# Adding v's bias in TensorE as three bf16 rows, and gelu of the last v tile ahead of the first tile's silu

## The diff under test

The bias is split into three bf16 rows (high, middle and low part), which VectorE computes during the convolution and puts on partitions 0, 32 and 64 of a zeroed tile. Each group of v gets a ninth matmul, ones times this tile over 96 partitions. The f32 tile `gz` and VectorE's add go; gelu reads PSUM and frees the bank. In ScalarE's list `ln_apply(0)` goes behind `ln_moments(1)` and `gelu_v(3)`; in VectorE's list `ln_scale(0)` goes behind `variance(1)` and `v_rows(3)`.

```diff
 # TensorE
     def v(t):
...
-            group(b, n, b.f32(), [(k.hnT1[:, q, at:at + 128], k.w_uv[:, q, 512:1024]) for q in range(8)])
+            group(b, n, b.f32(), [(k.ones_b[0:96, :], k.brow[0:96, :])]
+                  + [(k.hnT1[:, q, at:at + 128], k.w_uv[:, q, 512:1024]) for q in range(8)])
...
             pe.wait_ge(k.ld_win["uv"], 16)
+            pe.wait_ge(k.bias.sem, k.bias.count("low"))
             v(0)
 # ScalarE
     def gelu_v(t):
         for s in range(4):
-            out(k.r1, "v", t, s)
+            b = full(k.r1, "v", t, s)
...
-            i = act.activation(out=k.gv_t[:, 4 * (t % 2) + s, :], in_=k.gz[s % 2][:], func=AF.Gelu_apprx_tanh)
-            i.then_inc(k.gv.sem, k.gv.hit(t, s))
+            i = act.activation(out=k.gv_t[:, 4 * (t % 2) + s, :], in_=b.f32(), func=AF.Gelu_apprx_tanh)
+            i.then_inc(b.out, 1)
...
     gelu_u(2)
-    ln_apply(0)
     ln_moments(1)
     gelu_v(3)
+    ln_apply(0)
     rstd_v(3)
 # VectorE
+    def bias_rows():
+
+        dve.wait_ge(k.ld_bv, 16)
+        dve.wait_ge(k.stat.sem, k.stat.count("halo"))
+        dve.memset(k.brow[:], 0.0).then_inc(k.bias.sem, k.bias.hit("zero"))
+        dve.wait_ge(k.bias.sem, k.bias.count("zero"))
+        for j, nm in enumerate(("high", "middle")):
+            p = slice(32 * j, 32 * j + 1)
+            dve.tensor_copy(out=k.brnd[:], in_=k.bv[:]).then_inc(k.bias.sem, k.bias.hit("rounded", j))
+            dve.wait_ge(k.bias.sem, k.bias.count("rounded", j))
+            dve.tensor_copy(out=k.brow[p, :], in_=k.brnd[p, :]).then_inc(k.bias.sem, k.bias.hit(nm))
+            i = dve.tensor_tensor(out=k.bv[:], in0=k.bv[:], in1=k.brnd[:], op=ALU.subtract)
+            i.then_inc(k.bias.sem, k.bias.hit("left", j))
+            dve.wait_ge(k.bias.sem, k.bias.count("left", j))
+        dve.tensor_copy(out=k.brow[64:65, :], in_=k.bv[64:65, :]).then_inc(k.bias.sem, k.bias.hit("low"))
...
             expand(dve, k, k.tbd_v, ch + 2)
+        if ch == 0:
+            bias_rows()
 
     def v_rows(t):
         for s in range(4):
-            b = full(k.r1, "v", t, s)
...
-            i = dve.tensor_tensor(out=k.gz[s % 2][:], in0=b.f32(), in1=k.bv[:], op=ALU.add)
-            i.then_inc(b.out, 1)
-            if s > 0:
-                v_moments(t, s - 1)
-        v_moments(t, 3)
+            v_moments(t, s)
 
     def v_moments(t, s):
-        dve.wait_ge(k.gv.sem, k.gv.count(t, s))
+        out(k.r1, "v", t, s)
...
-    dve.wait_ge(k.ld_bv, 16)
     v_rows(0)
...
     v_normal(2)
-    ln_scale(0)
     variance(1)
     v_rows(3)
+    ln_scale(0)
     mixed(2)
```

More of the change, by code:

```diff
@@ L166, in declare @@
     k.y, k.ysq = flag("conv_plus_bias"), flag("conv_squared")
-    k.gv, k.bn, k.mv = flag("gelu_v"), flag("v_partial_moments"), flag("v_moments")
+    k.bn, k.mv = flag("v_partial_moments"), flag("v_moments")
+    k.bias = flag("v_bias_rows")
     k.lnv, k.rsv, k.vh = flag("v_log_variance"), flag("v_rstd"), flag("v_normal")
@@ L232, in declare @@
     k.ytmp = [tile("ytmp%d" % i, R6 + 10 * KB + 2 * KB * i, [128, 512], F32) for i in range(2)]
-    k.gz = [tile("gz%d" % i, R6 + 6 * KB + 2 * KB * i, [128, 512], F32) for i in range(2)]
+    k.brnd = tile("bias_rounded", R6, [128, 512], BF16)
+    k.brow = tile("bias_rows", R6 + KB, [128, 512], BF16)
     k.gv_t = tile("gv", R3, [128, 8, 512], BF16)
```

## The computation

```python
z = rmsnorm(x) @ w_in + b_in
za, zg, zu, zv = split(z)                      # 512 columns each
conv_out = silu(layernorm(causal_conv(za * sigmoid(zg))))
u = gelu(zu)
v = layernorm(gelu(zv))                        # zv = rmsnorm(x) @ w_in[:, 1536:2048] + b_in[1536:2048]
gm_out = u * (causal 128x128 mixing of v, per head, + b_s)
h = x + concat(conv_out, gm_out) @ w_out
# then cross attention, SwiGLU and a last rmsnorm
```

## Baseline

| | before |
|---|---|
| time, median of 3 runs | 921.39 us (920.51 to 921.45) |
| profiled execution: its own time, span of the slowest core | 919.6 us, 918.3 us |
| spans of the 8 cores | 909.4 to 918.3 us |
| TensorE matmul busy | 826.4 us (90%) |
| VectorE busy | 446.4 us (49%) |
| ScalarE busy | 308.5 us (34%) |
| GpSimd busy | 80.6 us (9%) |
| TensorE's mean granted clock, slowest core | 0.954 of full speed |

### Its profile

How to read it: one execution, slowest core, us unless ns; L and a number is a source line. 1 busy time by engine, 2 the same in 40 slices (tenths; PEclk the granted TensorE clock), 3 DMA queues, 4 the chain that set the end, 5 groups by cost and what they waited for, 6 DMA issues and landing times.

```text
span 918.3 us, 12628 instructions; the slowest of 8 cores (909.4 to 918.3 us)
## 1 busy us (share of the span) xinstructions
PE 826.4 (90%) x4182; PEld 404.9 (44%) x4256; DVE 446.4 (49%) x679; ACT 308.5 (34%) x589; POOL 80.6 (9%) x72
## 2 busy tenths in 40 slices
PE   1768999969999899999589999999999999999991
PEld 1334594434448344443234444444444444444440
DVE  2457555778673576775235323332333333344544
ACT  2653135556765444443011111111111111125662
POOL 3035003235100000001000000100001000000000
PEclk9989959989999999999889999999999999999996
DMA  9871614004999844356932000280000900001122
GB/s 176 197 231 28 112 17 77 1 1 61 188 180 175 143 79 83 70 104 87 183 74 47 1 1 1 39 134 0 1 1 2 158 14 1 1 24 69 70 92 115
DMA packets 79150, 69.68 MB, mean 76 GB/s; under 512 B 52048, under 2 KB 64336, under 8 KB 78832
## 3 DMA queue, kind: packets, MB, share of 16 engines
q0 software_dynamic: 22032, 34.11, 24.1%
q1 hardware_dynamic: 57056, 34.76, 15.7%
HBM read 82.01 MB, written 8.39 MB: 98 GB/s over the span
## 4 chain that ended last, share of the span: by engine, by line
PE 74%; DMA 7%; DVE 6%; issue 5%; ACT 4%; SPq 3%; POOL 1%; DVEq 0%; ACTq 0%; POOLq 0%
PE psB L489 36%; PE psA L489 32%; DMA sb_w_glu<-w_in 3%; SPq L331 3%; DMA sb_h<-x 2%; ACT sb_junk L815 1%; DMA sb_hnT<-sb_hs 1%; PE psA L702 1%; DVE sb_h L1323 1%; PE psB L601 1%; PE psA L601 1%; PE psB L600 1%; PE psA L600 1%; PE psB L702 1%; DMA sb_PT<-sb_P 1%
## 5 line engine op out<-in xcount | busy, mean ns | idle before, releaser
L1323 DVE TENSOR_TENSOR sb_h<-psB,sb_h 128x512 f32<-128x512 f32 x113 | 76.9, 690 | 60.9 <-PE psB L489 60.4
L815 ACT ACTIVATE sb_junk<-sb_h 128x1024 bf16<-128x1024 f32 x64 | 67.5, 1055 | 79.4 <-DVE sb_h L1323 64.8
L489 PE MATMUL psB<-sb_hnT,sb_wg 128*128 128x512 bf16 x335 | 81.5, 383 | 14.0 <-DMA sb_hnT<-sb_hs 13.3
L1065 ACT ACTIVATE sb_sg<-psB 128x512 f32<-128x512 f32 x43 | 25.7, 597 | 183.7 <-PE psB L489 183.6
L489 PE MATMUL psB<-sb_wd,sb_hmid 128*128 128x512 bf16 x349 | 84.3, 379 | 1.4 <-DVE sb_hmid L1454 1.1
L489 PE MATMUL psA<-sb_hnT,sb_wg 128*128 128x512 bf16 x354 | 84.4, 379 | 0.3
L1454 DVE TENSOR_TENSOR sb_hmid<-psB,sb_sg 128x512 bf16<-128x512 f32 x44 | 30.4, 692 | 110.2 <-PE psB L489 109.1
L1065 ACT ACTIVATE sb_sg<-psA 128x512 f32<-128x512 f32 x45 | 26.9, 597 | 167.4 <-PE psA L489 163.4
L489 PE MATMUL psA<-sb_hnT,sb_wu 128*128 128x512 bf16 x347 | 82.6, 379 | 0.2
L489 PE MATMUL psB<-sb_hnT,sb_wu 128*128 128x512 bf16 x346 | 82.3, 379 | 0.4
L489 PE MATMUL psA<-sb_wd,sb_hmid 128*128 128x512 bf16 x338 | 81.9, 379 | 0.5
(11 more groups left out here) (161 smaller groups left out, 1060.1 us busy)
## 6 DMA issues: line engine op xcount, KB each, us to landing
sb_h<-x SPq DMA_DIRECT2D x16, 512.0 KB, 11.2
out<-sb_yb SPq DMA_DIRECT2D x16, 512.0 KB, 2.7
sb_wg<-ffn_w_gate_up POOLq DMA_DIRECT2D x2, 1536.0 KB, 16.9
sb_wu<-ffn_w_gate_up POOLq DMA_DIRECT2D x2, 1536.0 KB, 25.9
sb_wd<-ffn_w_down POOLq DMA_DIRECT2D x2, 1536.0 KB, 33.9
sb_wg<-ffn_w_gate_up POOLq DMA_DIRECT2D x2, 1280.0 KB, 13.4
sb_wu<-ffn_w_gate_up POOLq DMA_DIRECT2D x2, 1280.0 KB, 21.0
sb_wd<-ffn_w_down POOLq DMA_DIRECT2D x2, 1280.0 KB, 26.4
```

Source lines behind the costliest of these rows:

```text
L489: i = pe.matmul(out, lhsT=l, rhs=r, start=(j == 0), stop=(j == m - 1))
L815: i = act.activation(out=junk[:], in_=k.h[:, g, :], func=AF.Square, accum_out=k.stat_t[:, si, g:g + 1])
L1065: act.activation(out=k.sgb[m % 2][:], in_=b.f32(), func=AF.Silu).then_inc(b.out, 1)
L1323: i = dve.tensor_tensor(out=k.h[:, g, hf * 512:(hf + 1) * 512], in0=b.f32(), in1=k.h[:, g, hf * 512:(hf + 1) * 512], op=ALU.add)
```

## On the chip

The edit hardly moved the run time (+0.28%).

| | before | after |
|---|---|---|
| time, median of 11 executions | 921.15 us | 923.59 us |
| ratio, 95% interval | | 1.0028 [1.0019, 1.0038] |
| profiled execution: its own time, span of the slowest core | 919.6 us, 918.3 us | 923.56 us, 922.2 us |
| mean span of the eight cores (before: 30 executions beside the experiments; after: 10 beside the change) | 915.0 us | 917.9 us |
| first convolution matmul to first matmul of the keys, median of the eight cores (lowest to highest) | 166.7 us (166.2 to 167.0) | 169.4 us (169.2 to 169.6) |

The account below looks back on a forecast made before the run. TensorE was taken as nearly always busy; its saved stops (7.9 us) and slow clock (about 3.5) were set against matmuls, bias rows and VectorE's postponed scaling, which decides: 0.3 us later, forecast 921.9 us, range 917.8 to 925.8.

Parts of the forecast that it names:

- the outcome that was given 0.31: Whole kernel: slower than before, beyond the 0.2% band; chance 0.31.
- the likeliest one (0.43): Whole kernel: no change, time within 0.2% of before; chance 0.43.
- The stops at the last v, 6.2 and 1.71 us, and their slow clock go: TensorE around the mixing of tile 2 and last u: 7.9 us of idle and about 3.5 us of slow clock go.
- Sixteen more matmuls cost 3.5 us, all on the path: v groups on TensorE: sixteen added bias matmuls at 0.22 us each, 3.5 us, all ahead of the last v's end.
- The bias rows take 3.8 us and hold TensorE back by about 2: Convolution: eight VectorE operations take 3.8 us, VectorE idles 1.3 there, so TensorE starts the last channel about 2 us later.
- The last v ends near 199.6: Last v group on TensorE: ends near 199.6 us, after the added matmuls and the later start on the last channel.
- The projection waits for the products, and so the end is 0.3 us later: Ahead of the projection: mixing's products start at 207.85, against 207.60 before; TensorE idles about 4 us; sum 0.3 us later.
- the sum: Whole kernel: stops and slow clock saved against matmuls, bias rows and VectorE's later scaling, netting 0.3 us later.
- Up to 1.2 us if the clock falls: New gap ahead of the projection: if the clock falls there, up to 1.2 us later instead of 0.3.
- Its term for the clock: New gap ahead of the projection: a possible clock fall, raising the loss from 0.3 us to up to 1.2.
- Its term for VectorE: Tile 0's scaling, 6.5 us from about 201.3, makes the mixing's products start at 207.85 against 207.60, and the projection waits.

## Afterwards

### Why the prediction was right on most of the mechanism and short on the size

The forecast was no change, 921.9 us within 917.8 to 925.8; measured were 923.59 us, slower by 0.28% [0.19, 0.38], inside the range, but in the outcome that was given 0.31, not in the likeliest one (0.43). The main cause of the slowdown is the bias by TensorE: without the change in the order of the two lists it cost 3.25 us in the stretch from the first convolution matmul to the first matmul of the keys (169.95 against 166.7 us). With the lists changed as well the loss was 2.7 (169.4). The move in the lists brought the start of the output projection back from 3.8 us later than before to 0.6 (medians of the eight cores), but it put the stop, and with it the fall of the clock, right ahead of the projection: its first sixteen matmuls took 6.2 us where they took 3.45.

Point by point, for the profiled core, positions with the 1.7 us taken off by which its convolution started later:

- "The stops at the last v, 6.2 and 1.71 us, and their slow clock go": right. Neither wait is in the trace after, the last u takes 7.08 us for 32 matmuls, where 31 took 9.58, and the mixing ahead of it 1.08 us and not 1.92.
- "Sixteen more matmuls cost 3.5 us, all on the path": right, 0.22 us each in the trace. Without them the stretch was 3.45 us shorter. The Trainium skill, "TensorE: Matmul & The Clock Gate", section "Wait — 56ns, not 53.3ns?", gives 215.7 ns from start to start for 512 columns at full clock; the trace agrees (0.22 us), and taking only 96 rows saved nothing.
- "The bias rows take 3.8 us and hold TensorE back by about 2": mis-sized. They took 4.2 us, and TensorE waited 2.7 for the last channel group's weights. Computed earlier, where VectorE was idle, they cost the convolution nothing, and on cores 4 to 7 the stretch was 2.9 us shorter (166.7 against 169.6).
- "The last v ends near 199.6": 200.7, 1.1 us later, 0.7 of it from the rows. VectorE followed at the distances forecast (1.7 and 6.6 us): the scaling of tile 0 began at 202.4 instead of 201.3, the mixing's products at 209.0 instead of 207.85, where they began at 207.60 before.
- "The projection waits for the products, and so the end is 0.3 us later": the wait is there (4.95 us, about 4 forecast), but the sum is taken at the wrong place. Before, TensorE came to the projection only at 213.58, 1.9 us behind the end of VectorE's fourth product, where 0.57 are enough after. So VectorE had 1.3 us to spare, and although it came 1.4 us later the projection started at 213.64, as good as unchanged.
- "Up to 1.2 us if the clock falls", that is 0.9 for the clock: it fell, to 0.50, and the projection's first sixteen matmuls took 6.21 us and not 3.45, 2.8 more. With the stop filled up to 1.50 us by matmuls the clock stayed, and from the projection's start to the keys all cores needed 64.2 to 64.4 us, as before the change (63.6 to 64.3), against 65.2 to 66.5.

So the step that failed is the sum. Its term for the clock, 0.9 us and only as a possibility, measured 2.8 on the profiled core; a stop of 6 us had been seen to bring the clock down, and taking one of 4 us as a mere chance was the weak place. Its term for VectorE was counted as if nothing lay between the products and the projection, where 1.3 us did. That a late v (1.1 us) and this slack nearly cancel is luck. In TensorE's own terms the books close: gone are 7.9 us of stops and 3.3 of slow clock, new are 3.5 us of matmuls, 2.8 of a longer convolution, 4.95 of stop and 2.8 of slow clock, which makes about 2.8 us; this core's stretch grew by 2.8.

The move in the two lists didn't pay for the bias. Alone it shortened the stretch by 1.15 us (165.55), and in time it can't be told from nothing (ratio 0.9993 [0.9978, 1.0009]). It takes the stop away ahead of the mixing and sets up one of 6.0 us ahead of the projection, because VectorE scales tile 0 only behind the last v's moments, and the mixing's products wait behind that. The 1.15 us is a low figure, since in that profiled execution the clock fell a second time, to 0.81 for 15.1 us on cores 0 to 3; cores 4 to 7, where that lasted 3.9 to 6.1 us, gained 2.1.

Open remain three things. The costs of the rows and of the matmuls were not taken out together. With the matmuls left out the slowest core's time fell by only 1.2 us where the mean of the cores fell by 3.1. And why the clock fell to 0.81 in three of the seven profiled executions (the move alone, the rows computed early, the ninth matmul left out) and not in the other four is open; each kernel has one profiled execution, so the stretches of these three carry it.

### What to carry to other kernels

Where one engine's stop is taken away by letting another engine do a job later, follow that other engine's list past the job: the stop comes back where the postponed work is next needed, with its fall of the clock. Add up such a sum on the engine that sets the pace, here from TensorE's start of the projection, and take the price of a slow clock from rows of the kernel: four matmuls at 1.9 us and not at 1.03. Moving an add from an engine with idle time (VectorE, 49% busy) to the one that has none ahead of the stop puts its full price on the path: here 16 matmuls, 3.5 us, for adds whose removal shortened the two stops by 3.1 us (6.2 and 1.7 before, 4.8 with the bias by TensorE and the lists as before). And a few microseconds of one-time preparation belong into a stretch where their engine is seen idle, a wait of 5.4 us here, not behind the next piece that another engine waits for.

### What the runs showed of the hardware that was not expected

- Cores that run the same program in one execution come back from half clock at different moments: with the move alone, behind a 6.0 us stop, core 2 ran three groups of four matmuls at 1.9 us and core 4 two (the third took 1.55). The Trainium skill, "TensorE: Matmul & The Clock Gate", section "Part 1: The HAM clock gate", says that the number of slow matmuls varies from run to run; here it varies between the cores of a single run.
- In three of the seven profiled executions the granted clock was 0.81, neither of the two levels, in the midst of dense matmuls of the projection: for 15.1 us on each of cores 0 to 3 and for 3.9 to 6.1 on cores 4 to 7 with the move alone, for 15.1 and 3.9 to 4.5 us with the rows computed early, and for 4.1 to 5.3 us on cores 4 to 7 only without the ninth matmul. Four matmuls then took 1.22 us and not 1.03. It ended while the matmuls went on: the slowest core with the move alone ran at 0.81 from 226 to 238 us and at 1.00 from 240 to 246, TensorE busy throughout.
- One row isn't cheaper for VectorE than a whole tile: a cast of 512 values from f32 to bf16 on one partition took 0.42 us, and 0.43 on 128. A copy of 512 bf16 values on one partition took 0.28, the f32 subtraction of 128x512 0.67 to 0.69.
